# Moving the sparse block's input product into the tail of the feed-forward ahead of it

### What is the reference?

```python
def conv_ffn(x, ...):                       # ends with
    gate, val = jnp.split(u, 2, axis=-1)
    return (jax.nn.silu(gate) * val) @ w_down

x = layer_norm(DN_ALPHA * x + f, ln_g[i, 1], ln_b[i, 1])     # 512 rows of 1024

def dsa_attention(x, w_in, ...):
    h = x @ w_in                                             # 1024 -> 456
    c_q, c_kv, k_idx, w_idx = jnp.split(h, [256, 384, 448], axis=-1)
    c_q, c_kv = rms_norm(c_q, q_norm_g), rms_norm(c_kv, kv_norm_g)
    q, q_idx = c_q @ w_uq, c_q @ w_qidx
    k_idx = layer_norm(k_idx, kidx_g, kidx_b)
    w_idx = w_idx * (IDX_HEADS ** -0.5 * IDX_DIM ** -0.5)
    ...                                                      # keys and values from c_kv
    bias = rel_bias[t5_bucket(dist)]                         # added to the logits
```

### What was edited?

The loads of `w_in`, the norm vectors and the four output weights move into the feed-forward (behind the eighth block of the down product), into tensors that outlive it. The turned rows stay in SBUF (`xT` for all four tiles; `x4T` is gone). The input product, the norms and the turning of the latent rows run at the end of the feed-forward. The sparse stage that is left starts with the output products; the bias product comes after the first eight of them (`BIAS_AT`).

```diff
 def projected_ffn(...):                                     # SyncE
+                if onward:
+                    sp.wait_ge(block_done, LAST // 2)
+                    sp.dma_start(win[:], d["dsa_w_in"].rearrange("(k p) n -> p k n", p=P)).then_inc(win_loaded, 16)
+                    sp.dma_start(vec[:], over_partitions(d["dsa_vecs"])).then_inc(win_loaded, 16)
+                    for to, name in zip(weights, ("dsa_w_uq", "dsa_w_qidx", "dsa_w_uk", "dsa_w_uv")):
+                        sp.dma_start(to[:], d[name].rearrange("(k p) n -> p k n", p=P)).then_inc(onward_loaded, 16)
                 for i in range(TT):
                     sp.wait_ge(x2_done, i + 1)
                     sp.dma_start(d[x_out][tok(i), :], xr[:, i]).then_inc(out_stored, 16)
-                    if xT_out and i:
-                        sp.wait_ge(copied2, i)
-                        sp.dma_start(d[xT_out]...[:, :, tok(i - 1)], xT[:, (i - 1) % 2]).then_inc(...)
...
                                                             # TensorE
+                def inward(i):
+                    pe.wait_ge(copied2, i + 1)
+                    for k in range(KD):
+                        mm = pe.matmul(acc[:, 2 * i, 0:DSA_IN], xT[:, k, tok(i)], win[:, k, :], start=(k == 0), stop=(k == KD - 1))
+                    mm.then_inc(in_done, 1)
+
+                def turn_latent(i):
+                    pe.wait_ge(latent_done, i + 1)
+                    for c, rows in enumerate((hrow[:, i, 0:P], hrow[:, i, P:QL], hrow[:, i, QL:QL + KL],
+                                              ki2[:, i].rearrange("p a b -> p (a b)"))):
+                        mm = pe.transpose(acc[:, 2 * i + 1, c * P:(c + 1) * P], rows, ident[:])
+                    mm.then_inc(turned3, 1)
+
+                if onward:
+                    pe.wait_ge(win_loaded, 32)
+                    inward(0)
+                    inward(1)
                     turn_rows(TT - 1, x2_done, turned2)
+                    inward(2)
+                    turn_latent(0)
+                    inward(3)
+                    for i in range(1, TT):
+                        turn_latent(i)
...
                                                             # ScalarE
+                if onward:
+                    act.wait_ge(block_done, LAST // 2)
+                    for i in range(TT - 1):
+                        copy_turned(i)
+                    copy_in(0)
+                    copy_turned(TT - 1)
+                    for i in range(1, TT):
+                        copy_in(i)
+                    for i in range(TT):
+                        act.wait_ge(turned3, i + 1)
+                        act.activation(lat[:, :, tok(i)], ..., ACT.Copy)
+                        act.activation(kiT[:, tok(i)], ..., ACT.Copy).then_inc(turn_copied3, 1)
...                                                          # GpSimd, VectorE: the norms, as in sparse_projections before
-def sparse_projections(nc, d, o):
+def sparse_projections(nc, d, o, onward, loaded):
     M = 640
+    BIAS_AT = 8
...                                                          # SyncE
                 sp.dma_start(rb[:], d["rel_bias"]).then_inc(bias_loaded, 16)
                 sp.dma_start(hot[:], d["buckets"]).then_inc(bias_loaded, 16)
-                sp.dma_start(x[:], d["x4T"].rearrange("(k p) t -> p k t", p=P)).then_inc(x_loaded, 16)
-                sp.dma_start(win[:], ...)                    # and the loads of vec, ident, wuq, wqi, wuk, wuv
                 sp.wait_ge(bias_copied, 2)
                 sp.dma_start(d["fb"], fb[:].unsqueeze(1).to_broadcast([AH, P, M])).then_inc(bias_stored, 16)
                 sp.wait_ge(bias_stored, 16)
...                                                          # TensorE
-                pe.wait_ge(bias_loaded, 32)
-                pe.matmul(op[0:AH, 0, :], rb[:], hot[:, 0:W], start=True, stop=True).then_inc(bias_done, 1)
-                pe.matmul(op[0:AH, 1, 0:M - W], rb[:], hot[:, W:M], start=True, stop=True).then_inc(bias_done, 1)
-                pe.wait_ge(x_loaded, 32)
-                ...                                          # input product and turning of the latent rows
+                pe.wait_ge(loaded, 64)
                 for n, (parts, _, _) in enumerate(outs):
+                    if n == BIAS_AT:
+                        pe.wait_ge(bias_loaded, 32)
+                        pe.matmul(bias[0:AH, 0, :], rb[:], hot[:, 0:W], start=True, stop=True).then_inc(bias_done, 1)
+                        pe.matmul(bias[0:AH, 1, 0:M - W], rb[:], hot[:, W:M], start=True, stop=True).then_inc(bias_done, 1)
...                                                          # VectorE
                 for n in range(1, len(outs), 2):
+                    if n > BIAS_AT and n < BIAS_AT + 2:
+                        dve.wait_ge(bias_done, 2)
+                        dve.tensor_scalar(fb[:, 0:W], bias[0:AH, 0, :], -1.0, None, ALU.mult).then_inc(bias_copied, 1)
+                        dve.tensor_scalar(fb[:, W:M], bias[0:AH, 1, 0:M - W], -1.0, None, ALU.mult).then_inc(bias_copied, 1)
                     dve.wait_ge(bank_done, n + 1)
```

More of the change, by code:

```diff
@@ L35 @@
 KEPT_BASE = 102
+LATENT_BASE = 106
 @contextmanager
@@ L2103, in _, with projected_ffn @@
                     dve.tensor_copy(total[:, t + 1, 0:W], ob[:, 2 * t, :]).then_inc(evicted, 1)
-def projected_ffn(nc, d, x, w, n, x_in, x_out, xT_out):
+def projected_ffn(nc, d, x, w, n, x_in, x_out, onward=None, onward_loaded=None):
     ALPHA = 4.0 ** 0.25
@@ L2124, in projected_ffn @@
                "tap_done", "conv_done", "silu_done", "h_done", "h_hi", "h_lo", "block_done", "vec2_loaded", "tile2_done",
-               "averaged2", "rooted2", "x2_done", "turned2", "copied2", "stored0", "stored1", "out_stored") as (
+               "averaged2", "rooted2", "x2_done", "turned2", "copied2", "win_loaded", "in_done", "in_copied",
+               "summed3", "rooted3", "latent_done", "turned3", "turn_copied3", "out_stored") as (
             p0_loaded, p1_loaded, p2_loaded, p3_loaded, p_hi, p_lo, rows_loaded, vec_loaded, tile_done,
@@ L2129, in projected_ffn @@
             silu_done, h_done, h_hi, h_lo, block_done, vec2_loaded, tile2_done, averaged2, rooted2, x2_done, turned2, copied2,
-            stored0, stored1, out_stored), ExitStack() as ctx:
+            win_loaded, in_done, in_copied, summed3, rooted3, latent_done, turned3, turn_copied3, out_stored), ExitStack() as ctx:
         sb, ps = tensors(nc, ctx)
@@ L2139, in projected_ffn @@
         rs = sb("pf_rs", [P, 2, TT])
-        mhalf = sb("pf_mhalf", [P, 1])
+        mhalf = sb("pf_mhalf", [P, 2])
         cw = sb("pf_cw", [P, 2 * C, 3])
@@ L2155, in projected_ffn @@
             hl = sb("pf_hl", [P, C, T], F32R)
-        xT = cv[:].rearrange("p u s t -> p (u s t)").rearrange("p (u k t) -> p u k t", u=2, k=KD)
+        if onward:
+            lat, kiT, wi, vec, weights = onward
+            with ExitStack() as own:
+                sb, _ = tensors(nc, own)
+                hrow = sb("pf_hrow", [P, TT, DSA_IN])
+                ki2 = sb("pf_ki2", [P, TT, 2, 64])
+                junk = sb("pf_junk", [P, QL])
+                bs3 = sb("pf_bs3", [P, TT, 6])
+                mv3 = sb("pf_mv3", [P, TT, 2])
+                st3 = sb("pf_st3", [P, TT, 3])
+                rt3 = sb("pf_rt3", [P, TT, 3])
+            with ExitStack() as own:
+                sb, _ = tensors(nc, own)
+                hold = sb("pf_hold", [P, (6 + C) * T])
+                xT = sb("pf_xT", [P, KD, T])
+                win = sb("pf_win", [P, KD, DSA_IN])
         acc = ps("pf_acc", [P, 2 * TT, W])
@@ L2307, in _ @@
                     mm.then_inc(tile2_done, 1)
-                    if xT_out and i:
+                    if onward and i:
                         turn_rows(i - 1, x2_done, turned2)
-                if xT_out:
-                    turn_rows(TT - 1, x2_done, turned2)
+                def inward(i):
[13 more added lines that the diff above has]
+                    inward(1)
+                    turn_rows(TT - 1, x2_done, turned2)
+                    inward(2)
[3 more added lines that the diff above has]
+                        turn_latent(i)
             @block.scalar
@@ L2357, in _, with copy_turned, copy_in @@
                     act.activation(slot(b)[0], raw[:, b % 2], ACT.Copy).then_inc(w_hi, 1)
-                if xT_out:
+                def copy_turned(i):
+                    act.wait_ge(turned2, i + 1)
+                    act.activation(xT[:, :, tok(i)], turn(i), ACT.Copy).then_inc(copied2, 1)
+                def copy_in(i):
+                    act.wait_ge(in_done, i + 1)
+                    act.activation(hrow[:, i, :], acc[:, 2 * i, 0:DSA_IN], ACT.Copy).then_inc(in_copied, 1)
+                if onward:
+                    act.wait_ge(block_done, LAST // 2)
[5 more added lines that the diff above has]
+                        copy_in(i)
                     for i in range(TT):
[L2360 to L2363, removed]
```

(98 more changed lines are left out.)

### What does the profiler show before the change?

How to read it: one execution, slowest core, us unless ns; L and a number is a source line. 1 busy time by engine, 2 the same in 40 slices (tenths; PEclk the granted TensorE clock), 3 DMA queues, 4 the chain that set the end, 5 groups by cost and what they waited for, 6 DMA issues and landing times. The chain is left out here.

```text
span 3903.1 us, 60558 instructions
## 1 busy us (share of the span) xinstructions
PE 3599.1 (92%) x23229; PEld 2925.0 (75%) x23229; DVE 2331.3 (60%) x3609; ACT 1485.0 (38%) x2431; POOL 1343.3 (34%) x831
## 2 busy tenths in 40 slices
PE   8999997989989998999995997995999978889998
PEld 4787766879989998888883345994788854678887
DVE  5712176409998877888885664337466225755652
ACT  3212264325539982333331342221255303434540
POOL 3634301536783335432220001314243511323353
PEclk9999998999999999999997998997899988698999
DMA  7633402545688889999995242101433345023331
GB/s 283 206 105 120 151 23 98 171 143 178 211 255 315 322 322 375 359 373 351 354 348 153 89 130 97 58 4 46 136 92 97 119 125 88 1 100 96 97 110 62
DMA packets 377773, 659.66 MB, mean 169 GB/s; under 512 B 24504, under 2 KB 236216, under 8 KB 374372
## 3 DMA queue, kind: packets, MB, share of 16 engines
q1 hardware_dynamic: 329100, 479.76, 38.2%
q0 software_dynamic: 36864, 134.23, 9.2%
q10 hardware_dynamic: 11608, 42.88, 2.8%
HBM read 556.60 MB, written 100.19 MB: 168 GB/s over the span
## 5 line engine op out<-in xcount | busy, mean ns | idle before, releaser
L94 PE MATMUL ex_hb<-wb_x_hi,ex_uh 128*128 128x384 f32 x1024 | 351.2, 343 | 23.1 <-POOL ex_ul L1805 23.1
L2371 POOL TENSOR_TENSOR pf_wl<-pf_raw,pf_wh 128x2048 fp32r<-128x2048 f32 x48 | 221.2, 4610 | 395.0 <-ACT pf_wh L2318 395.0
L95 PE MATMUL ex_hb<-wb_x_lo,ex_uh 128*128 128x384 f32 x1024 | 345.1, 337 | 0.0
L96 PE MATMUL ex_hb<-wb_x_hi,ex_ul 128*128 128x384 f32 x1024 | 344.9, 337 | 0.0
L94 PE MATMUL es_ob<-es_vh,es_ah 128*128 128x512 f32 x768 | 300.5, 391 | 12.0 <-DVE es_al L2091 12.0
L94 PE MATMUL pf_acc<-wb_x_hi,pf_wh 128*128 128x512 f32 (+2 forms) x768 | 302.1, 393 | 4.7 <-DVE wb_x_lo L2413 4.7
L95 PE MATMUL pf_acc<-wb_x_lo,pf_wh 128*128 128x512 f32 (+2 forms) x768 | 301.7, 393 | 0.0
L96 PE MATMUL pf_acc<-wb_x_hi,pf_wl 128*128 128x512 f32 (+2 forms) x768 | 301.7, 393 | 0.0
L95 PE MATMUL es_ob<-es_vl,es_ah 128*128 128x512 f32 x768 | 300.0, 391 | 0.0
L96 PE MATMUL es_ob<-es_vh,es_al 128*128 128x512 f32 x768 | 300.0, 391 | 0.0
L2073 POOL DMA_INDIRECT es_near<-in_peer_v,wb_picked x128 | 163.9, 1281 | 359.5 <-DVE wb_po L2094 335.8
(11 more groups left out here) (512 smaller groups left out, 9255.8 us busy)
## 6 DMA issues: line engine op xcount, KB each, us to landing
ex_u<-in_uT SPq DMA_DIRECT2D x128, 512.0 KB, 4.8
es_v<-in_peer_v SPq DMA_DIRECT2D x31, 2048.0 KB, 16.9
pf_raw<-in_w_up SPq DMA_DIRECT2D x88, 512.0 KB, 5.1
ip_raw<-in_w_in SPq DMA_DIRECT2D x112, 256.0 KB, 4.2
scratch_act<-ex_ge SPq DMA_DIRECT2D x128, 192.0 KB, 5.0
scratch_G<-eg_gates ACTq DMA_DIRECT2D x12, 2048.0 KB, 9.5
es_ge<-scratch_act SPq DMA_DIRECT2D x31, 768.0 KB, 6.2
es_g<-scratch_G SPq DMA_DIRECT2D x31, 768.0 KB, 9.9
```

The source lines that it names most:

```text
L94: pe.matmul(out, left[0], right[0], start=start, stop=False)
L95: pe.matmul(out, left[0], right[1], start=False, stop=False)
L96: return pe.matmul(out, left[1], right[0], start=False, stop=stop)
L2371: pool.tensor_tensor(wl[:, u], raw[:, u], wh[:, u].bitcast(F32), ALU.subtract).then_inc(w_lo, 1)
```

### How long did it take before?

| | before |
|---|---|
| time, median of 3 runs | 3906.1 us (3902.88 to 3907.67) |
| the profiled execution's own time | 3904.95 us |
| its span in the profile | 3903.1 us |
| mean granted TensorE clock | 0.947 |
| PE busy (share of the span) | 3599.1 us (92%) |
| DVE, ACT, POOL busy | 60%, 38%, 34% |

### What did the forecast say?

TensorE's chain was taken to bound the two stages, with the sparse stage then waiting for the bias store. 27 us won and 36 us lost put the attention 9 us later: 3915.5 us, range 3908 to 3920.

### What happened to the run time?

Run time stayed within half a per cent, up by 0.22%.

| | before | after |
|---|---|---|
| time, median of 15 runs each | 3906.1 us (3899.54 to 3909.66) | 3914.2 us (3907.75 to 3919.34) |
| ratio to before, 95% interval | | 1.0022 (1.0015 to 1.0029), +8.6 us (5.9 to 11.3) |
| the profiled execution's own time, its span | 3904.95, 3903.1 us | 3914.48, 3912.7 us |
| mean granted TensorE clock | 0.947 | 0.945 |

The kernel is slower by 0.22%, a small difference, but its interval leaves out 1. The timeline of TensorE after the change, from the third turn to the attention, answers to the earlier trace rows: start, duration, line, operation, count, idle time before it.

The account below looks back on a forecast made before the run.

Parts of the forecast that it names:

- the chain that ends last: Around the change, two stages with a barrier between them: the chain of work that ends last was said to run through TensorE.
- the sum: Whole kernel: 27 us won, 36 us lost to the exposed store, attention 9 us later, 3915.5 us.
- The gain: Input product moved behind the third turn: output products start near 3214.4 us instead of 3241.2, 27 us earlier.
- four tiles of 6.1 us: Input product behind the third turn's end at 3179.2 us; with one turn of 1 us it ends at 3205.
- the chain of norm and turn: End of the feed-forward: last copy to last turned copy, 7.45 us as before, so it ends near 3212.8 us.
- The loss: Sparse stage waits for the exposed bias store, landing near 3287 us: 36 us lost, attention near 3289 against 3279.7.
- Eight query products, the bias product and two copies: Ahead of the bias store in the sparse stage: 16.3 us plus an estimated 2 us; store starts near 3233.
- The rival, a store that runs faster on a free queue: Bias store at 140 GB/s takes 37.5 us, attention near 3274, time 3900 us; no chance of its own given.

### Why was the prediction right?

**The main cause.** The change starts the sparse attention later, because the stage ahead of it now waits for the store of the bias rows. That store takes 53.8 us alone. It used to go out before the input product and landed while the output products ran, 14 us before their end. Now the input product has moved away, and the store goes out only behind eight output products, with some 20 us of products left to cover it: TensorE sat idle for 34.8 us before the attention started. With the bias rows made on 128 partitions, so that the same store landed in 15.1 us, the changed kernel took 3879.8 us instead of 3914.2. With the bias product ahead of the first output product it took 3901.4 us, so the late start is some 13 us of the loss, and the missing cover the rest. In the kernel before, moving only the bias product and its copies behind eight output products took it from 3907.8 to 3942.3 us (one run). The prediction also said that the chain that ends last runs through TensorE here; the profile's chain does not reach back to this stage, so no view shows that, and the sum does not need it.

**The gain, forecast as 27 us.** The prediction took four tiles of 6.1 us right behind the third turn (the transposes of the third tile's rows), and the chain of norm and turn behind the last one, from the spacing of the same operations before. It put the start of the output products at 3214.4 us; they started at 3212.28. Counted from the third turn it is 35.3 us, forecast 36.2, so the gain was 27.8 us on that count. The 6.1 us of a tile were read at full clock, which the prediction does not say. That clock was there again: it was 1.00 (2.4 GHz) from 3170 to 3200 us, in which stretch TensorE was never idle. Windows of the profile after (stretch, length, busy us of TensorE's matmuls, its weight loads, VectorE, ScalarE and GpSimd with counts, granted clock, DMA share, GB/s):

```profile
3170.00:3180.00 10.00, 10.00 (x46) 7.68 (x45) 6.09 (x9) 1.02 (x1) 1.88 (x2) 1.00 0.13 53
3180.00:3190.00 10.00, 10.00 (x27) 4.90 (x26) 5.41 (x16) 0.55 (x1) 3.59 (x6) 1.00 0.13 52
3190.00:3200.00 10.00, 10.00 (x36) 5.60 (x35) 4.13 (x22) 2.02 (x3) 2.33 (x6) 1.00 0.01 2
```

**The loss, forecast as 36 us.** The loss is the wait for the store, as the gain that it eats up and the later start of the attention together: 27 and 9 us by the forecast, 27.8 and 7.4 us measured from the third turn. Eight query products, the bias product and two copies were put at 18.3 us; the store went out 18.9 us after the first product. The store was put at 52 us, from 5.24 MB at the 100 GB/s that it showed once the loads had landed, plus 2 us to start; it took 53.8 us to land. The Trainium skill, SBUF — State Buffer, section "Door 1: The DMA port swizzle", says that a transfer's rate goes by how many of 16 ports its partitions reach, and gives 104 GB/s for partitions 0 to 15 and 328 GB/s for all 128 at 1 MiB. The traces agree on the rule: 100 to 101 GB/s from 16 partitions, 395 GB/s in the store's full stretch from 128, where the larger figure is that of a store of 5.24 MB and not of 1 MiB.

**The rival, a store that runs faster on a free queue.** By it the store would have moved 140 GB/s, and the time would have been 3900 us. It fell: with no other transfer in flight and the engines idle the store moved 100 to 101 GB/s. In the profile before it had moved the same 100 GB/s once the loads had landed, which is why the rate could be read there.

**The sum.** Forecast: the attention 9 us later, 3915.5 us (3906.1 plus 9 is 3915.1; the difference is rounding). Measured: 6.2 us later, or 7.4 us counted from the third turn; the time rose by 8.6 us (5.9 to 11.3). The rest of the 9.6 us between the two profiled spans lies behind the change. The attention, whose work was not touched, took longer. Windows from its start to its last transposes, with the columns as above, before the change and after it:

```profile
3279.70:3443.70 164.00, 137.51 (x688) 96.48 (x688) 117.77 (x429) 77.61 (x220) 56.47 (x69) 0.72 0.08 27
```

```profile
3285.90:3452.90 167.00, 143.61 (x687) 101.44 (x688) 117.79 (x429) 77.47 (x220) 56.51 (x69) 0.67 0.08 26
```

The same instructions, VectorE busy for the same time, but TensorE busy for 6 us more at a mean granted clock of 0.67 instead of 0.72. The sum had no term for that, and no run isolated it. The idle time ahead of the attention does not order it: the stretch took 165.6 us behind 35.8 us of idle time (the kernel before with the late bias product), but 169.3 us behind 19.1 us (the changed kernel with the bias product first), and 164.9 us in the changed kernel with the store from 128 partitions. So the mechanism was right, and its terms came out within some 2 us; that the sum came within 1.3 us of the measured time is in part luck, since the attention started earlier than forecast and then ran longer.

### What carries over to other kernels?

When work is moved out of a stage, list what it was covering there: a transfer that the stage's end waits for does not move with it, and its time to landing, started at its new place, has to fit under what is left. Read a transfer's own rate from a stretch in which it runs alone, and compare it with others in the same trace; a rate four times lower is a reason to look at how many partitions it touches before its order is tuned. Here the early issue brought the attention's start forward by some 13 us. The wider source brought it forward by 33.7 us, after which TensorE's wait at the barrier was no longer than before the change.

### What did the runs show of the hardware?

- The rate of this store from SBUF to DRAM followed its partitions, at the same piece size and total: 100 to 101 GB/s from 16, 395 GB/s from 128. With a quarter of the copies from 16 partitions it was 98 to 99 GB/s. On 16 partitions the queues' busy share read 0.92 while they moved a quarter of that: the share says that packets are under way, not that they move at full rate.
- A transfer cut by partitions was slower. The 4 MB of bias diagonals landed in 14.4 us as one transfer to 128 partitions; as four of 32, each landed 8.3 to 22.3 us after its issue. In that stretch the queues moved 201 GB/s with a busy share of 1.06. The four parts also read the same quarter of the rows in DRAM, so the runs do not show that the cut alone is the cause. The Trainium skill, DMA: Bandwidth & Descriptors, section "Rules for kernel authors", says that two transfers to disjoint partition halves serialize, and to use one of 128 partitions; the trace agrees, for four parts.
- For the same attention code the stretch from its start to its last transposes was 164.0 us in the profile before, 167.1 after, 169.3 with the bias product first, 165.6 in the kernel before with the bias product late, and 164.9 with the store from 128 partitions. The mean granted clock was 0.72, 0.67, 0.68, 0.69 and 0.69. A stage that was not touched differed by up to 5.3 us between profiles; with one profile of each kernel it stays open what sets it.
